# Sample attention and last weight folds reordered on TensorE, VectorE and ScalarE

**Trace summary.** How to read it: one execution, slowest core, us unless ns; L and a number is a source line. 1 busy time by engine, 2 the same in 40 slices (tenths; PEclk the granted TensorE clock), 3 DMA queues, 4 the chain that set the end, 5 groups by cost and what they waited for, 6 DMA issues and landing times.

```text
span 980.3 us, 13630 instructions
## 1 busy us (share of the span) xinstructions
PE 915.1 (93%) x4762; PEld 741.9 (76%) x4762; DVE 456.3 (47%) x582; ACT 355.3 (36%) x521; POOL 241.3 (25%) x245
## 2 busy tenths in 40 slices
PE   6998999999999999999999999984699998999994
PEld 5876888888888868746688888873587877888873
DVE  5666222112211112432323332356868798777884
ACT  6853221022102111423322221345236576465552
POOL 0011000000000100000000110120335587788784
PEclk9998999999999999999999999997699999999998
DMA  9984011101110598573000004495358979776722
GB/s 372 389 287 131 1 54 43 43 1 44 43 43 1 208 391 336 204 291 128 1 1 0 1 11 154 160 337 170 92 199 324 346 252 364 264 292 226 260 73 88
DMA packets 42315, 162.34 MB, mean 166 GB/s; under 512 B 11945, under 2 KB 16425, under 8 KB 31736
## 3 DMA queue, kind: packets, MB, share of 16 engines
q1 hardware_dynamic: 25728, 129.32, 35.4%
q0 software_dynamic: 15216, 27.33, 8.2%
q10 hardware_dynamic: 1296, 4.72, 1.2%
HBM read 144.51 MB, written 44.71 MB: 193 GB/s over the span
## 4 chain that ended last, share of the span: by engine, by line
PE 69%; DMA 13%; DVE 5%; issue 5%; POOL 4%; ACT 2%; POOLq 0%; DVEq 0%; ACTq 0%; SPq 0%
PE ps L1630 11%; PE ps L1632 11%; PE ps L1631 11%; DMA acc_rows<-x,idxr 7%; PE ps L565 5%; PE ps L567 4%; PE ps L566 4%; DMA x<-acc_rows,idx 4%; PE ps L1047 3%; PE ps L1057 2%; PE ps L593 2%; PE ps L548 2%; PE ps L550 2%; PE ps L549 2%; POOL xg L1716 1%
## 5 line engine op out<-in xcount | busy, mean ns | idle before, releaser
L1855 DVE TENSOR_TENSOR Wl<-raw,Wh x45 | 102.8, 2294 | 39.2 <-ACT Wh L1798 39.2
L1798 ACT CAST Wh<-raw x45 | 85.4, 1910 | 14.2 <-issue 12.9
L1630 PE MATMUL ps<-Wh,e_xTh 128*128 (+1 forms) x216 | 87.8, 407 | 0.9 <-DVE e_xTl L1860 0.9
L565 PE MATMUL ps<-f_win_h,f_hTh 128*128 128x512 f32 x216 | 85.9, 398 | 0.6 <-DVE f_hTl L457 0.6
L1631 PE MATMUL ps<-Wl,e_xTh 128*128 (+1 forms) x216 | 85.2, 394 | 0.0
L1632 PE MATMUL ps<-Wh,e_xTl 128*128 (+1 forms) x216 | 85.0, 393 | 0.0
L567 PE MATMUL ps<-f_win_l,f_hTh 128*128 128x512 f32 x216 | 84.4, 391 | 0.0
L566 PE MATMUL ps<-f_win_h,f_hTl 128*128 128x512 f32 x216 | 84.2, 390 | 0.0
L274 POOL TENSOR_SCALAR f_st<-f_st 128x1 f32<-128x1 f32 x20 | 4.3, 217 | 270.9 <-ACT f_junk L354 223.9
L1716 POOL DMA_INDIRECT xg<-h_rows,idx x28 | 47.6, 1700 | 49.0 <-DVE idx L1575 29.2
L1630 PE MATMUL ps<-f_rg_h,f_cTh 128*128 128x512 f32 x144 | 56.8, 394 | 0.0
(11 more groups left out here) (318 smaller groups left out, 2015.1 us busy)
## 6 DMA issues: line engine op xcount, KB each, us to landing
raw<-in_w_e SPq DMA_DIRECT2D x48, 1024.0 KB, 6.9
t_ring<-in_kc SPq DMA_DIRECT2D x8, 1024.0 KB, 12.1
t_ring<-in_vc SPq DMA_DIRECT2D x8, 1024.0 KB, 8.7
f_win_raw<-in_w_in SPq DMA_DIRECT2D x3, 2048.0 KB, 23.1
f_xin<-in_x SPq DMA_DIRECT2D x9, 512.0 KB, 3.5
x_rows<-f_xin SPq DMA_DIRECT2D x9, 512.0 KB, 2.6
acc_rows<-x SPq DMA_DIRECT2D x9, 512.0 KB, 5.5
f_rg_raw<-in_w_out SPq DMA_DIRECT2D x2, 2048.0 KB, 11.1
```

Of the source, the lines that this page charges most:

```text
L565: pe.matmul(ps[:, bank, :], hTh[:, c, :], win_h[i][:, c, :], start=(c == 0), stop=False)
L1630: pe.matmul(out, xh, wh, start=(n == 0), stop=False)
L1798: act.copy(Wh[q][:, ds(off, PIECE)], raw[q][:, ds(off, PIECE)]).then_inc(hi_ok[q], 1)
L1855: dve.tensor_tensor(Wl[q][:, ds(off, PIECE)], raw[q][:, ds(off, PIECE)], Wh[q][:, ds(off, PIECE)].bitcast(F32), ALU.subtract).then_inc(lo_ ...
```

**Old kernel.**

| what | value |
|---|---|
| median of 3 runs | 982.33 us (982.24 to 984.95) |
| profiled execution | 982.24 us, span 980.3 us |
| TensorE (PE) busy over the span | 915.1 us, 93% |
| PE busy in 409 to 480 us of the span | 69.25 of 71.00 us, granted clock 1.00 in all seven stretches |
| VectorE (DVE), ScalarE (ACT) busy in the same stretch | 24.68 and 20.32 us |
| the largest part of the chain from 408 to 478 us by line | `fold` of values times w_o, 25.1% |
| the first scores matmul of prompt tile 1 starts | 473.68 us |
| the clearing of the unused sample rows (L981, VectorE) | 0.91 us |
| sample output product (L1166, PE) | 4.51 and 2.80 us, with `turn(1)`, 1.09 us, between |

**Computes.**

```python
def memory_attention(h, mem_k, mem_v, w_q, w_o):
    q = (h @ w_q).reshape(b, l, X_HEADS, X_HEAD_DIM)
    s = jnp.einsum('blhd,bmhd->bhlm', q, mem_k).astype(jnp.float32) * (X_HEAD_DIM ** -0.5)
    p = jax.nn.softmax(s, axis=-1).astype(h.dtype)
    o = jnp.einsum('bhlm,bmhd->blhd', p, mem_v).reshape(b, l, D_MODEL)
    return o @ w_o
...
    x = x + memory_attention(rmsnorm(x, g_xattn), mem_k, mem_v, w_xq, w_xo)
```

**Patch.** Only the order of calls in this stage, and two semaphore counts that go with it, are changed. On TensorE `sample_values(0)` runs before `turn_p(1)`; `sample_values(1)` runs after `fold(13)`, ahead of `turn(0)`; `fold(15)` runs after the scores of prompt tile 0; and `turn(1)` runs after the whole sample output product instead of inside it. ScalarE and VectorE follow: `sample_out` comes ahead of `hi_hT(0)`, and `lo_hT(1)` comes after the clearing and the two additions that finish the sample rows. No work is added or removed.

```diff
@@ ScalarE
         exps(1, 4, ES[:, 1, :], SCALE)
-        for k in range(8, 14):
+        fold_hi(8)
+        fold_hi(9)
+        fold_hi(10)
+        for k in range(11, 14):
             fold_hi(k)
+        sample_out(0)
+        sample_out(1)
         hi_hT(0)
         square(0)
-        sample_out(0)
-        sample_out(1)
         fold_hi(14)
         square(1)
         fold_hi(15)
@@ VectorE
         turned_p(0)
+        fold_lo(10)
+        fold_lo(11)
         turned_p(1)
-        for k in range(10, 14):
-            fold_lo(k)
+        fold_lo(12)
+        fold_lo(13)
         lo_hT(0)
         turned_o(0)
+        fold_lo(14)
         turned_o(1)
-        fold_lo(14)
         fold_lo(15)
         maxima(2, 2, (sc_ps, 2))
         normalise(2, E[:, :])
-        lo_hT(1)
         dve.memset(X[ROWS_S:P, TS, :], 0.0)
         dve.wait_ge(outS_ps, 1)
         dve.wait_ge(zero_ok, 6 + 4)
@@
             last = dve.tensor_tensor(X[0:ROWS_S, TS, cols], xS2[rows, :], ps[rows, 6, :], ALU.add)
         last.then_inc(x2_ok, 1)
+        lo_hT(1)
@@ TensorE
         turn_p(0)
         fold(10)
+        sample_values(0)
+        fold(11)
         turn_p(1)
-        sample_values(0)
-        for k in range(11, 15):
-            fold(k)
+        fold(12)
+        fold(13)
+        sample_values(1)
         turn(0)
-        sample_values(1)
-        fold(15)
+        fold(14)
         turn_o(0)
         turn_o(1)
         scores(0, 0)
         scores(0, 1)
 
+        fold(15)
         pe.wait_ge(oT_ok, 2)
-        pe.wait_ge(fl_ok, NF)
+        pe.wait_ge(fl_ok, 15)
         for c in range(KC):
-            if c == 5:
-                turn(1)
             for g in range(2):
                 last = pe.matmul(ps[g * ROWS_S:(g + 1) * ROWS_S, 6, :], oT[:, c, :], w_o[:, c, g * 512:(g + 1) * 512],
                                  start=(c == 0), stop=(c == KC - 1))
         last.then_inc(outS_ps, 1)
+        pe.wait_ge(fl_ok, NF)
+        turn(1)
```

**Forecast.** The prediction took TensorE to bound the stage, so only its pauses count: 0.95, 1.3 and about 3.6 us, together about 5.8, on 982.3 give 988.1 us. It predicted 988.0 us, range 985.4 to 989.8.

**After the run.** Run time went up by 0.62%.

The changed kernel took 989.36 us (median of 9 runs, 987.19 to 993.52) against 984.11 us for the kernel before in the same comparison (9 runs, 980.93 to 986.31). The ratio is 1.0062, 95% interval 1.0042 to 1.0083: 6.1 us slower on 982.33 us, between 4.1 and 8.2; the two medians alone differ by 5.3 us. Executions of either kernel spread over 5 to 6 us, so single spans say little. The profiled execution of the changed kernel had a span of 984.5 us, 4.2 above the 980.3 of before.

What follows compares the result with a forecast made beforehand.

Steps and rivals of the forecast that it cites:

- The first wait: Before sample_values(0): it still starts at 427.05 us, and turn_p(1), which filled the wait, comes behind it; plus 0.95 us.
- The clock behind the pauses: Behind TensorE's pauses: the forecast had no term for the clock and passed the 5.8 us through with nothing added.
- The starting time: Time of the kernel before, to which the delay was added: 982.3 us.
- The second wait: Before sample_values(1): ready to start at 442.0 us, its loads usable between 442.4 and 443.9; plus 0.4 to 1.9, say 1.3 us.
- The third pause: Before the scores of tile 1: VectorE's serial row ends at 479.5 us, TensorE runs dry near 475.8; plus about 3.6 us.
- Passing through: From the scores of tile 1 to the end: no TensorE pause absorbs the delay, so all 5.8 us arrive.
- way to the other side: Second loads before 442 us, VectorE's row earlier, later stages swallow part: 984 us; chance of within 0.3% was 0.10.

Runs made afterwards that it cites:

- a second comparison: The whole change, unaltered, timed again in more rounds against the kernel before: 989.80 us, ratio 1.0071 (1.0048 to 1.0094).

**Why the direction and mechanism were right, and which terms were off.**

**Main cause.** The reordered kernel is slower because TensorE, which sets the pace of this stage, stands idle 6.7 us instead of 1.75 us between the second sample scores and the scores of prompt tile 1; that stretch grew from 64.29 to 69.18 us with the same work in it. The largest part is the pause of 3.41 us behind `turn(1)`. With fold(15), `turn(1)` and `lo_hT(1)` back in their old places and the sample values left early, this pause was gone and the stretch was 66.14 us. The other 1.85 us are nearly all waits for cached values.

**Forecast and time.** The forecast was 988.0 us, 5.8 us slower, with a range of 985.4 to 989.8. Measured were 989.36 us and a ratio of 1.0062, 6.1 us on the old time (4.1 to 8.2); a second comparison gave 989.80 us and 1.0071. The direction was right, and so was the mechanism: the three pauses of TensorE that were forecast stand in the trace. That 5.8 stands so near to 6.1 is partly luck: the three pauses were forecast as 5.8 us in all and added 4.9 us in the first profile and 5.3 in the second, and what lies between them and the ratios was in no term. The steps that were off:

- **The first wait, the step that failed.** The forecast was that the first sample values start as long after the sample scores as before, so that the moved `turn_p(1)`, no longer a filler, adds 0.95 us of idle time. It added 0.44 us in the first profile (1.75 to 2.19) and 0.73 in the second (to 2.48), about half to three quarters of the term. `turn_p(1)` filled 0.88 us; the rest of the miss is that the values were there 17.22 and 17.52 us after the start of the sample scores instead of 17.66. In the four other kernels with this order and no filler it was 17.18 to 17.49 us. Why the values came earlier was not tried, and there is one profile of the old order only, so that it is the order that does it is not shown.
- **The clock behind the pauses, put at nothing without a reason.** The forecast let the delay pass through to the end and added nothing. In the profiles, the granted clock of TensorE fell to 0.50 for about 3 us behind the pause of 3.4 us in two of three profiles that have it, and behind the first pause (2.15 us) in one of the six where that is unfilled. Each fall cost 1.5 to 1.6 us. An estimate from these counts is 2/3 x 1.6 + 1/6 x 1.6 = 1.3 us on average, which would bring the 4.9 to 5.2 us by which the stretch grew to 6.2 to 6.5, where the ratios give 6.1 and 7.0. That the falls add this much is not shown: the intervals of the two ratios (4.1 to 8.2 and 4.7 to 9.3 us) hold the growth of the stretch alone, the first profile of the changed kernel has no fall in this stage, and the second, which has one, is the shortest of its six executions. Falls also stand where nothing was changed, as in the first profile of the changed kernel at about 809 to 813 us, around the end of a pause of 2.40 us. The Trainium skill, page "TensorE: Matmul & The Clock Gate", section "What's actually happening", says that the chip sets TensorE's clock by how busy the engine has recently been; the three falls in this stage, each behind a pause, agree with that.
- **The starting time.** The sum began at 982.3 us, the median of three runs. Later medians of the same kernel were 984.1, 985.1 and 984.3 us. A range laid around the first three runs sat about 2 us too low.

**The second wait** was forecast as 1.3 us, from when the last bytes of the four loads move and how long after that TensorE had been released before. It measured 1.08 and 1.13 us, and halving the bytes of these four loads removed it. The Trainium skill, page "DMA: Bandwidth & Descriptors", section "Anatomy of one DMA — SWDGE (gpsimd) path", states for transfers issued from GpSimd that the semaphore can only fire once the last byte is confirmed landed. The loads here are issued from SyncE; their trace shows the same order, with bytes ending near 425.5 us and TensorE released at 427.05, but not what the 1.5 us between are spent on.

**The third pause** was forecast as 3.6 us, from VectorE's row of remainder, maxima, softmax, clearing, additions and `lo_hT(1)` behind a late fold(15). It measured 3.41, and the row 11.5 us where 11.9 were forecast (467.6 to 479.5 us). The forecast did not say how its causes share it: with fold(15) back in place and `turn(1)` still behind the whole product, 2.36 us of pause stayed; with fold(15) late and `turn(1)` back inside the product, 0.56 us. Moving `turn(1)` out of the product is the larger of the two by far; alone they make 2.92 us, together 3.41.

**Passing through.** That the prompt tiles would absorb nothing was right but for a small part. From the scores of tile 1 to the first matmul of the routing behind the tiles it took 201.38 us before and 200.95 in the changed kernel; in the six other profiles it was 200.96 to 201.38 in four, and 202.46 and 202.57 in the two with a fall of the clock behind the third pause. From that matmul to the end of the span it took 305.2 us before, 307.1 and 304.2 in the two profiles of the changed kernel, and 305.4 to 310.4 in the five others. No instruction was changed there, and this spread of 6 us is why the totals show so little of single parts; what makes it was not tried. The forecast's way to the other side, loads that land before TensorE asks for them and later stages that swallow part, did not come about.

**What to carry to other kernels.**

When an engine is busy all the time, look at what stands behind each wait as filler before reordering: a transpose whose result must go through two other engines (2.4 us here for ScalarE's rounded copy, VectorE's remainder and the hand-over) has to be followed by work that doesn't need it. Moving a consumer of a load earlier doesn't move the load; if the next load is released by that consumer, the whole chain of loads sets the time, and only work placed ahead of the consumer fills the wait for it. Where a pause of some microseconds appears on TensorE, look also at the granted clock behind it. And where whole executions differ by more than the change is worth, measure between two fixed instructions in the trace, on both sides of the change and behind it.

**What the hardware showed that was not expected.**

- Behind pauses of 2.15, 3.40 and 3.41 us the granted clock of TensorE fell to 0.50 in some executions and stayed there for about 3 us (the 1.2 GHz level); in other executions pauses of 2.19 to 3.41 us left it at 1.00. Once it fell only after 1.2 us of renewed work (pause ends at 477.82, first slow matmul at 479.08). Each fall cost 1.5 to 1.6 us.
- A plain f32 product of 128 by 512 was two instructions started 0.43 us apart, 0.88 us in all (6.17 us for 7 products), while in the split form, where a product is made of three matmuls of rounded parts and remainders, each of the three started 0.23 us after the last.
